# A hybrid decoder layer on one core: another order of row tiles in the prologue, earlier bias and weight loads ahead of the experts, and a rearranged last expert

## Chip, core and metric

The kernel runs on 1 core of a Trainium2 chip. The metric is the device time of one execution in microseconds (us), given as the median of the runs. TensorE (PE) multiplies matrices into PSUM, which has eight banks of 512 float32 columns; VectorE (DVE), ScalarE (ACT) and GpSimd (POOL) compute; SyncE (SP) and POOL issue DMAs.

## The reference, cut to what matters

16 meta tokens are put ahead of 512 tokens of 1024 features. One layer follows, then a last RMSNorm, and the meta tokens are dropped. All in float32.

```python
h = concat([meta, x])                                  # 528 x 1024
z = rmsnorm(h, g_mix) @ w_in                           # 1024 x 8192, split in eight
a = conformer_conv_branch(zc_v, zc_g, ...)             # GLU, conv of 31 taps, LayerNorm, w_conv_out
r = hgrn2_branch(zq, zf, zi, zg, ...)                  # 8 heads, chunks of 128, w_rnn_out
h = h + (sigmoid(ga) * a + sigmoid(gb) * r) @ w_o
# MoE: 32 experts, each token goes to its top 4
gu  = x_e @ w_gu[e] + b_gu[e]                          # 1024 x 2048
hdn = (clip(up, -7, 7) + 1) * (min(gate, 7) * sigmoid(1.702 * gate))
y   = hdn @ w_dn[e] + b_dn[e]                          # 1024 x 1024
h   = h + sum over the 4 experts of gate_weight * y
out = rmsnorm(h, g_final)[16:]
```

## The kernel before, in words

Every engine runs a program of its own, and semaphores order them. Each big product is made of three matmuls on numbers split in a high part (ACT copies to the narrower type) and a low part (DVE subtracts): high x high, high x low, low x high. So a block of weights has to be loaded by SP, split by ACT and split by DVE before PE can use it.

**Prologue.** `ROW_TILES = (0, 1, NT, 2, 3)` is the order of the token tiles: tiles 0 and 1, the meta rows, tiles 2 and 3. For each, ACT finds the root of the mean square, the rows are scaled, PE turns them (`turn_row_tile`, L571), DVE multiplies by the gain into `u_fm` (`turned(p)`, L1419), ACT makes `u_hi` (`u_high`, L1024) and DVE makes `u_lo` (`u_low(p)`, L1426). DVE's order of these steps is written out by hand, with `mixer_low(0, 0)` (L1431), the low half of the first weights, among them. PE's first unit (`first_unit`, L703 to L705) is in two halves: the first needs the low parts of the first three tiles and those of the weights, the second needs all five.

**Mixer.** Eight heads, 64 units of w_in (L610) with the convolution and the recurrence beside them, then the two output matrices (L748) and w_o (`h_half`, L813 to L815, semaphore `wo_done`, eight counts). Routing is interleaved with w_o: POOL stores each row tile of the normed rows to DRAM (L491), PE counts ranks (`last_ranks`, L849 and L854) and makes the table of slots (`table_tile`, L860). `keep_busy(count)` (L888) issues matmuls whose results nothing reads.

**From w_o to the experts.** SP loads the first four units of expert 0's w_gate_up as soon as the last output matrix is used. It then waits for the first gather (`gathered`), asks for the biases (four DMAs), for units 4 to 7 and two units of expert 1, and waits for `bias_lo` before it goes on, because two weight buffers lie over `bias_raw`. ACT and DVE split the biases (L1316, L1804) between the units of expert 0. POOL gathers the 96 rows of an expert (L503), PE turns them (`turn_x`, L571), ACT and DVE split them (L1278, L1843).

**Experts.** An expert has 8 units for gate and up (96 matmuls of L914 to L916 and 4 for the bias, L929) and 4 for down (48 matmuls). Twelve raw buffers rotate, four for the high parts; `unit_used`, `hi_done` and `lo_done` pass units on. Expert 0 and the last one are written out, 1 to 30 are a loop. The down product of an expert runs behind the gate and up product of the next. At the last expert, PE does the whole down of expert 30, then turns the last hidden rows (`turn_h_last`), then does the last down. Results are scaled by the gate, and POOL adds them to h in DRAM by a scatter (L508).

**End.** `more_passes` repeats everything if an expert has more than 96 rows: five passes, each asked with a branch of its own, on every engine. Then DVE makes the gates per expert (L1943, L1945), PE turns them, ACT copies them, and PE multiplies them with the down biases (L1002, two matmuls for each of four row tiles). SP loads the four row tiles of h when the last scatter has landed (`all_scattered`, L429). For each tile DVE adds (L1959), ACT finds the root (L1370, L1373), DVE scales (`scaled`, L1950 and L1952), SP stores (L432).

## Time and profile before

| | us |
|---|---|
| median of 3 runs (lowest, highest) | 1825.62 (1823.47, 1828.5) |
| the profiled execution, its own time | 1822.19 |
| its span, first to last instruction | 1820.4 |
| PE busy | 1776.7 (98%) |
| DVE busy | 1575.4 (87%) |
| ACT busy | 1155.6 (63%) |
| POOL busy | 189.8 (10%) |
| share of the chain that ended last on PE | 88% |

The span has three stages: the prologue and the mixer up to about 640 us, the experts up to about 1793 us, and the end. An engine is idle between two instructions when the second waits; a row of the timeline names the idle time in brackets and what ended it. The matmuls are pipelined, so the start of one to the start of the next is what it costs.

### The profile page before, as it was taken

Reading aid. Unit: us, or ns where it says so; the run is one execution under the profiler, and the core shown is the slowest. Engines: PE = TensorE matmul, PEld = TensorE weight load, DVE = VectorE, ACT = ScalarE, POOL = GpSimd, SP = SyncE. Lnnn points to the kernel's source line nnn. Section 1 sums busy time; section 2 is a strip of 40 time slices with the busy share of each in tenths; the row PEclk is TensorE's granted clock in tenths of the full one; section 3 lists DMA queues with packets and bytes.
Section 4 is the critical chain, followed back from the end, with each engine's and each line's share of the span. In section 5 each row is a group of like instructions: output and inputs, shape, how many; then the busy total and the mean of one; then the engine's idle time right before and its main releaser. Section 6 shows DMA issues by size and latency. Waiting matters only on the chain.

```text
span 1820.4 us, 26674 instructions
## 1 busy us (share of the span) xinstructions
PE 1776.7 (98%) x9208; PEld 1496.4 (82%) x9208; DVE 1575.4 (87%) x1492; ACT 1155.6 (63%) x893; POOL 189.8 (10%) x172
## 2 busy tenths in 40 slices
PE   6999999999999989999999999999999999999996
PEld 6899998998768868788888888888888888888884
DVE  5898898988976378999999999999999999999994
ACT  5435555355553165777777777777777777777773
POOL 2000000000000010221111121121111112112000
PEclk9999999999999999999999999999999999999997
DMA  4222222222135259999999999999999999999973
GB/s 132 86 70 71 79 81 69 69 77 74 47 120 181 104 206 352 400 392 403 396 391 400 377 387 387 373 388 382 374 374 381 389 367 381 391 367 381 383 265 111
DMA packets 170386, 485.07 MB, mean 266 GB/s; under 512 B 12215, under 2 KB 94135, under 8 KB 137518
## 3 DMA queue, kind: packets, MB, share of 16 engines
q1 hardware_dynamic: 162606, 461.52, 66.7%
q0 software_dynamic: 7744, 23.08, 5.6%
q8 instruction: 22, 0.36, 0.1%
q14 instruction: 14, 0.11, 0.0%
HBM read 469.88 MB, written 18.87 MB: 268 GB/s over the span
## 4 chain that ended last, share of the span: by engine, by line
PE 88%; DVE 6%; DMA 3%; ACT 1%; issue 1%; SPq 0%; ACTq 0%; DVEq 0%; POOLq 0%
PE ps L914 18%; PE ps L610 18%; PE ps L916 18%; PE ps L915 18%; PE ps L571 3%; PE ps L748 2%; PE ps L638 2%; PE ps L929 2%; DMA raw_weights<-in_w_down_dram 1%; PE ps L813 1%; DVE mixer_weights_lo L1431 1%; PE ps L815 1%; PE ps L814 1%; PE ps L1002 1%; DVE conv_out_fm L1533 1%
## 5 line engine op out<-in xcount | busy, mean ns | idle before, releaser
L1837 DVE TENSOR_TENSOR weights_lo<-raw_weights,weights_hi 128x2048 fp32r<-128x2048 f32 x384 | 870.4, 2288 | 85.7 <-ACT weights_hi L1251 81.9
L1251 ACT ACTIVATE weights_hi<-raw_weights 128x2048 fp32r<-128x2048 f32 x384 | 733.7, 1918 | 238.2 <-PE ps L916 212.2
L914 PE MATMUL ps<-weights_hi,expert_rows_t_hi 128*128 128x512 f32 x1024 | 403.2, 394 | 5.4 <-DVE expert_rows_t_lo L1843 3.0
L916 PE MATMUL ps<-weights_hi,expert_rows_t_lo 128*128 128x512 f32 x1024 | 400.3, 391 | 0.0
L915 PE MATMUL ps<-weights_lo,expert_rows_t_hi 128*128 128x512 f32 x1024 | 400.2, 391 | 0.0
L914 PEld LDWEIGHTS ps<-weights_hi,expert_rows_t_hi 128*128 128x128 f32 x1024 | 193.3, 189 | 46.2 <-issue 3.6
L916 PEld LDWEIGHTS ps<-weights_hi,expert_rows_t_lo 128*128 128x128 f32 x1024 | 193.1, 189 | 40.4
L915 PEld LDWEIGHTS ps<-weights_lo,expert_rows_t_hi 128*128 128x128 f32 x1024 | 193.3, 189 | 39.2
L610 PE MATMUL ps<-u_hi,mixer_weights_hi 128*128 128x264 f32 (+1 forms) x752 | 206.8, 329 | 2.8 <-DVE q_fm L1464 2.0
L914 PE MATMUL ps<-weights_hi,hidden_t_hi 128*128 128x512 f32 x512 | 202.3, 395 | 2.4 <-DVE hidden_t_lo L1843 2.3
L610 PE MATMUL ps<-u_lo,mixer_weights_hi 128*128 128x264 f32 (+1 forms) x752 | 201.9, 322 | 0.0
L610 PE MATMUL ps<-u_hi,mixer_weights_lo 128*128 128x264 f32 (+1 forms) x752 | 201.6, 322 | 0.0
L916 PE MATMUL ps<-weights_hi,hidden_t_lo 128*128 128x512 f32 x512 | 199.5, 390 | 0.0
L915 PE MATMUL ps<-weights_lo,hidden_t_hi 128*128 128x512 f32 x512 | 199.3, 389 | 0.0
L1115 ACT ACTIVATE mixer_weights_hi<-mixer_weights 128x1024 fp32r<-128x1024 f32 x64 | 67.7, 1058 | 158.4 <-DMA mixer_weights<-in_w_in_dram 143.2
L1431 DVE TENSOR_TENSOR mixer_weights_lo<-mixer_weights,mixer_weights_hi 128x1024 fp32r<-128x1024 f32 x79 | 95.9, 1222 | 49.3 <-ACT mixer_weights_hi L1115 40.6
L610 PEld LDWEIGHTS ps<-u_hi,mixer_weights_hi 128*128 128x128 f32 x752 | 125.2, 188 | 15.2 <-DVE q_fm L1464 2.2
L610 PEld LDWEIGHTS ps<-u_lo,mixer_weights_hi 128*128 128x128 f32 x752 | 124.9, 188 | 11.5 <-issue 1.4
L610 PEld LDWEIGHTS ps<-u_hi,mixer_weights_lo 128*128 128x128 f32 x752 | 124.9, 188 | 10.9
L914 PEld LDWEIGHTS ps<-weights_hi,hidden_t_hi 128*128 128x128 f32 x512 | 96.2, 188 | 21.9 <-DVE hidden_t_lo L1843 2.5
L916 PEld LDWEIGHTS ps<-weights_hi,hidden_t_lo 128*128 128x128 f32 x512 | 96.1, 188 | 20.4
L915 PEld LDWEIGHTS ps<-weights_lo,hidden_t_hi 128*128 128x128 f32 x512 | 96.3, 188 | 19.0
(299 smaller groups left out, 2107.0 us busy)
## 6 DMA issues: line engine op xcount, KB each, us to landing
raw_weights<-in_w_gate_up_dram SPq DMA_DIRECT2D x256, 1024.0 KB, 9.1
raw_weights<-in_w_down_dram SPq DMA_DIRECT2D x128, 1024.0 KB, 8.9
mixer_weights<-in_w_in_dram SPq DMA_DIRECT2D x64, 512.0 KB, 4.1
mixer_weights<-in_w_conv_out_dram SPq DMA_DIRECT2D x8, 512.0 KB, 4.5
w_o_half<-in_w_o_dram SPq DMA_DIRECT2D x2, 2048.0 KB, 10.4
mixer_weights<-in_w_rnn_out_dram SPq DMA_DIRECT2D x7, 512.0 KB, 4.7
x_sb<-in_x_dram SPq DMA_DIRECT2D x4, 512.0 KB, 5.4
h_tm<-in_x_dram SPq DMA_DIRECT2D x1, 2048.0 KB, 16.4
```

The lines of the kernel that those rows point to most:

```text
L571: return pe.transpose(out, in_, ident[0:n, 0:n])
L610: last = mm(bank, lhsT=w[s % MW][:, k, :], rhs=t[:, k, tok], start=k == 0 and w is wm_hi and t is u_hi, stop=k == KD - 1 and w is wm_lo)
L638: last = mm(SC[bank][0:rows, (n % 2) * 256 + c * 64:(n % 2) * 256 + (c + 1) * 64].rearrange("p (b m) -> p b m", m=LEVELS[n]), lhsT=keys, r ...
L748: last = mm(ps[:, j % 4, :], lhsT=w[:, k, :], rhs=t[:, k * SEQ:(k + 1) * SEQ], start=k == 0 and w is w_high and t is hi, stop=k == KD - 1 ...
L914: mm(out, lhsT=hi[:, k, :], rhs=w_hi[:, s % SPL, w], start=start, stop=False)
L915: mm(out, lhsT=hi[:, k, :], rhs=w_lo[s % RAW][:, w], start=False, stop=False)
L916: return mm(out, lhsT=lo[:, k, :], rhs=w_hi[:, s % SPL, w], start=False, stop=stop)
L929: last = mm(ps[:, j, :], lhsT=sel_g[:], rhs=b_hl[:, j * 512:(j + 1) * 512], start=False, stop=True)
L1115: A(wm_hi[s % MW][:], wm[s % MW][:], ACT.Copy).then_inc(sem("mixer_hi"), 1)
L1251: A(w_hi[:, s % SPL, :], raw[s % RAW][:], ACT.Copy).then_inc(sem("hi_done"), 1)
L1431: TT(wm_lo[s % MW][:], wm[s % MW][:], wm_hi[s % MW][:].bitcast(F32), ALU.subtract).then_inc(sem("mixer_lo"), 1)
L1837: TT(w_lo[s % RAW][:], raw[s % RAW][:], w_hi[:, s % SPL, :].bitcast(F32), ALU.subtract).then_inc(sem("lo_done"), 1)
```

## The change

Three groups of edits.

**Prologue.** In DVE's order `turned(3)` moves ahead of `u_low(1)`, and `turned(4)` ahead of `u_low(3)`.

**From w_o to the experts.** SP asks for the biases right behind the first four units, and for units 4 and 5 when w_o is done; units 6 and 7 and those of expert 1 still wait for the first gather. `bias_raw` moves to a place that no weight buffer shares, and SP's wait for `bias_lo` goes. ACT splits the biases ahead of unit 2, DVE behind unit 0. `first_gates` also makes the gates per expert, from `by_choice`; PE turns them behind expert 0's gate matmuls, and ACT copies them behind the rows of expert 1. PE's `keep_busy(2)` and `keep_busy(1)` around the last ranks go, and `keep_busy(5)` behind the table becomes `keep_busy(6)`. The buffer `gate_act` goes: its values are written over `gate_sigmoid`.

**End.** PE turns the last expert's hidden rows in the middle of the down of expert 30, behind its second unit. They go to the buffers of the expert's input rows, and the last down goes to banks 0 and 1 of PSUM and doesn't wait for `y_ready`. ACT and DVE split the turned rows one unit earlier. The bias product of row tile i goes to the banks 2 * ((i + 1) % 4), and only the last tile waits for `all_scattered`. `more_passes` asks once whether any pass is needed.

```diff
-            with eng.Fori(1, PASSES) as r:
-                with eng.If(most > r * SLOTS):
+            with eng.If(most > SLOTS):
+                with eng.Fori(1, PASSES) as r:
                     one_pass(r)
...
@@ SyncE
-            sp.wait_ge(sem("gathered"), 16)
             for c in range(2):
                 sp.dma_start(b_raw[E * c:E * c + E, 0:2 * D], b_gate_up[0]).then_inc(sem("bias_landed"), 16)
                 sp.dma_start(b_raw[E * c:E * c + E, 2 * D:3 * D], b_down[0]).then_inc(sem("bias_landed"), 16)
-            for u in range(SPL, GU_U):
+            sp.wait_ge(sem("wo_done"), 2 * NT)
+            for u in range(SPL, SPL + 2):
+                load_unit(u, u, gu_src(0, u))
+            sp.wait_ge(sem("gathered"), 16)
+            for u in range(SPL + 2, GU_U):
                 load_unit(u, u, gu_src(0, u))
             for u in range(2):
                 load_unit(GU_U + u, GU_U + u, gu_src(1, u))
-            sp.wait_ge(sem("bias_lo"), 1)
...
@@ TensorE
-            keep_busy(2)
             last_ranks([NT - 1])
-            keep_busy(1)
...
-                    keep_busy(5)
+                    keep_busy(6)
...
                 last.then_inc(sem("slot_gates_done"), 1)
+                if isinstance(r, int):
+                    pe.wait_ge(sem("by_expert"), 1)
+                    for i in range(NT):
+                        last = tr(ps[0:2 * E, 4, i * P:(i + 1) * P], by_expert[:, i, :])
+                    last.then_inc(sem("by_expert_turned"), 1)
...
-                down(base + e - 1, unit - DN_U + e * STEP_U + GU_U, GU_U + GU_U)
+                down(base + e - 1, unit - DN_U + e * STEP_U + GU_U, GU_U + GU_U, range(2))
                 turn_h_last(base + e)
-                down(base + e, unit - DN_U + E * STEP_U, GU_U)
+                down(base + e - 1, unit - DN_U + e * STEP_U + GU_U, GU_U + GU_U, range(2, DN_U))
+                down(base + e, unit - DN_U + E * STEP_U, GU_U, bank=0, hi=xt_hi, lo=xt_lo)
+                pe.wait_ge(sem("y_ready"), base + E - 1)
...
-            pe.wait_ge(sem("by_expert"), 1)
-            for i in range(NT):
-                last = tr(ps[0:2 * E, 6, i * P:(i + 1) * P], by_expert[:, i, :])
-            last.then_inc(sem("by_expert_turned"), 1)
             pe.wait_ge(sem("by_expert_t"), 1)
             for i in range(NT):
+                if i == NT - 1:
+                    pe.wait_ge(sem("all_scattered"), 1)
                 for j in range(2):
-                    last = mm(ps[:, 2 * i + j, :], lhsT=by_expert_t[0:2 * E, i * P:(i + 1) * P],
+                    last = mm(ps[:, 2 * ((i + 1) % NT) + j, :], lhsT=by_expert_t[0:2 * E, i * P:(i + 1) * P],
...
@@ ScalarE
-            for u in range(2, SPL):
-                split_hi(16, u, u, first=True)
+            act.wait_ge(sem("bias_landed"), 64)
+            A(b_hl[0:64, :], b_raw[0:64, :], ACT.Copy).then_inc(sem("bias_hi"), 1)
+            split_hi(16, 2, 2, first=True)
...
                 gate_sigmoid(base, unit + GU_U)
                 xt_hi_out(base + 1)
+                if isinstance(r, int):
+                    act.wait_ge(sem("by_expert_turned"), 1)
+                    A(by_expert_t[0:2 * E, :], ps[0:2 * E, 4, :], ACT.Copy).then_inc(sem("by_expert_t"), 1)
...
-                for u in range(GU_U + SPL - 1, STEP_U + SPL - 2):
+                for u in range(GU_U + SPL - 1, GU_U + SPL + 1):
+                    peeled(first + u)
+                ht_hi_out(base + E - 1, xt_hi)
+                for u in range(GU_U + SPL + 1, STEP_U + SPL - 1):
                     peeled(first + u)
                 y_out(base + E - 2, E - 2, unit + PASS_U - DN_U)
-                ht_hi_out(base + E - 1)
...
@@ VectorE
             inverse_root(4)
+            turned(3)
             u_low(1)
             u_low(2)
             mixer_low(0, 0)
-            turned(3)
+            turned(4)
             u_low(3)
-            turned(4)
             u_low(4)
...
                 gates_by_choice()
+                dve.wait_ge(sem("by_choice"), 1)
+                for c in range(2):
+                    last = dve.reduce_sum(by_expert[:, :, c * E:(c + 1) * E],
+                                          by_choice[:].rearrange("p i k e -> p i e k"), AX_X)
+                last.then_inc(sem("by_expert"), 1)
...
-                for q in range(2):
-                    split_lo(unit + q, q)
+                split_lo(unit, 0)
+                if isinstance(r, int):
+                    bias_low()
                 xt_lo_out(base)
-                for q in range(2, SPL):
+                for q in range(1, SPL):
                     split_lo(unit + q, q)
...
-            dve.wait_ge(sem("y_ready"), E)
-            link(TT(oneh[:], oneh[:], gates[:].unsqueeze(3).to_broadcast([P, NT, TOPK, E]), ALU.mult))
-            for c in range(2):
-                last = dve.reduce_sum(by_expert[:, :, c * E:(c + 1) * E], oneh[:].rearrange("p i k e -> p i e k"), AX_X)
-            last.then_inc(sem("by_expert"), 1)
```

## Rows read from the trace of the kernel before

**Rows 1.** Stretches: busy us (and instructions) of each engine, TensorE's granted clock, DMA share, GB/s.

```profile
660.00:665.00 5.00, 5.00 (x12) 3.93 (x13) 4.90 (x6) 0.00 (x0) 0.37 (x1) 0.51 0.98 316
665.00:680.00 15.00, 13.86 (x61) 11.11 (x60) 9.83 (x6) 12.95 (x7) 0.00 (x0) 1.00 0.92 352
...
780.00:880.00 100.00, 100.00 (x472) 83.08 (x471) 93.02 (x53) 75.03 (x47) 16.42 (x12) 1.00 1.02 396
```

**Rows 2.** Timeline of the prologue: start, length, engine, instruction, idle before and releaser.

```profile
18.41 1.97 PE L571 MATMUL ps<-ident,x_sb 128*128 128x128 f32 x8 [1.39 <-ACT x_sb L1037]
...
19.53 1.22 DVE L1431 TENSOR_TENSOR mixer_weights_lo<-mixer_weights,mixer_weights_hi 128x1024 fp32r<-128x1024 f32 x1 [0.65 <-ACT mixer_weights_hi L1028]
...
20.81 0.59 PE L703 MATMUL ps<-u_hi,mixer_weights_hi 128*128 128x264 f32 x1 [0.43 <-DVE mixer_weights_lo L1431]
...
21.93 1.06 ACT L1024 ACTIVATE u_hi<-u_fm 128x1024 fp32r<-128x1024 f32 x1 [2.43 <-DVE u_fm L1419]
...
26.50 1.22 DVE L1426 TENSOR_TENSOR u_lo<-u_fm,u_hi 128x1024 fp32r<-128x1024 f32 x1 [1.12 <-ACT u_hi L1024]
...
27.78 0.39 PE L703 MATMUL ps<-u_hi,mixer_weights_hi 128*128 128x264 f32 x1 [2.71 <-DVE u_lo L1426]
```

**Rows 3.** PE's waits over the whole span: us, times, longest.

```profile
PE ps L610 <- DVE q_fm L1464: 2.0, 1, 2.0
```

**Rows 4.** Timelines of the engines from w_o to expert 1.

```profile
650.48 4.54 PE L888 MATMUL ps<-h_tm,ones 128*128 128x512 f32 x10
...
652.56 1.04 POOL L503 DMA_INDIRECT expert_rows<-u_rows,gather_rows  x1 [5.61 <-issue]
...
653.66 4.50 DVE L1837 TENSOR_TENSOR weights_lo<-raw_weights,weights_hi 128x2048 fp32r<-128x2048 f32 x2 [1.60 <-POOLq L535]
...
659.96 0.76 PE L914 MATMUL ps<-weights_hi,expert_rows_t_hi 128*128 128x512 f32 x1 [2.33 <-DVE expert_rows_t_lo L1843]
...
666.68 1.92 ACT L1251 ACTIVATE weights_hi<-raw_weights 128x2048 fp32r<-128x2048 f32 x1 [8.14 <-DMA raw_weights<-in_w_gate_up_dram]
...
672.16 2.76 ACT L1316 ACTIVATE bias_hi_lo<-bias_raw 64x3072 fp32r<-64x3072 f32 x1
...
674.95 3.35 DVE L1804 TENSOR_TENSOR bias_hi_lo<-bias_raw,bias_hi_lo 32x3072 fp32r<-32x3072 f32 x1 [0.37 <-ACT bias_hi_lo L1316]
...
680.81 0.50 PE L914 MATMUL ps<-weights_hi,expert_rows_t_hi 128*128 128x512 f32 x1 [1.95 <-DVE weights_lo L1837]
...
688.93 0.82 PE L571 MATMUL ps<-ident,expert_rows 96*128 96x96 f32 x8
...
692.72 0.47 PE L914 MATMUL ps<-weights_hi,expert_rows_t_hi 128*128 128x512 f32 x1 [0.30 <-DVE expert_rows_t_lo L1843]
```

**Rows 5.** DMA issues from 636 to 660 us: count, KB each, us to landing.

```profile
u_rows<-u_tm POOLq DMA_DIRECT2D x1, 512.0 KB, 2.9
```

**Rows 6.** Timelines of the engines at the last expert and the end.

```profile
1771.14 1.22 DVE L1872 SCALAR_TENSOR_TENSOR up_act<-gate_act,up_act 96x1024 f32<-96x1024 f32 x1
...
1781.93 0.50 PE L914 MATMUL ps<-weights_hi,hidden_t_hi 128*128 128x512 f32 x1 [2.32 <-DVE hidden_t_lo L1843]
...
1795.00 1.94 DVE L1945 TENSOR_REDUCE gates_by_expert<-one_hot 128x128 f32<-128x512 f32 x2
...
1796.98 1.28 ACT L1363 ACT_TABLE_LOAD   x1 [2.74 <-issue]
...
1799.01 14.02 PE L1002 MATMUL ps<-bias_hi_lo,gates_by_expert_t 64*128 64x512 f32 x16 [1.39 <-ACT gates_by_expert_t L1365]
...
1800.67 1.78 SPq L429 DMA_DIRECT2D final_rows<-h_rows_and_spare  x4
...
1804.09 1.22 DVE L1959 TENSOR_TENSOR final_rows<-final_rows,ps 128x1024 f32<-128x1024 f32 x1 [7.15 <-DMA final_rows<-h_rows_and_spare]
...
1813.14 1.22 DVE L1959 TENSOR_TENSOR final_rows<-final_rows,ps 128x1024 f32<-128x1024 f32 x1 [0.80 <-PE ps L1002]
...
1816.10 1.28 DVE L1952 SCALAR_TENSOR_TENSOR final_rows<-final_rows,rstd,g_final_bc 128x1024 f32<-128x1024 f32 x1
```

63 lines of the change are left out of this document (28 added, 35 removed).

## The prediction

> **What bounds the kernel now.** I read the busy times of the page first, then the chain that ended last, then PE's own list of waits, and then the timeline around each of those waits; the stretches gave the clock and the DMA list the landings. The reader is to see two things. In the loop over the experts PE is never idle: 100.00 us of matmuls in 100 us, at the full clock, while DVE is busy for 93 of them [rows 1]. Nothing can be won there without fewer matmuls, and whatever comes earlier ahead of the loop stays earlier behind it. So the change, which takes no product away, can only win where PE waits, where PE runs at its lower level, or behind the last product; there are three such places, one for each group of edits. A matmul of 512 columns costs 13.86/61 = 0.227 us at granted clock 1.00 (2.4 GHz) and 5.00/12 = 0.417 at 0.51 (1.2 GHz) [rows 1].
>
> **Prologue.** PE's first unit needs the low half of its weights (ends at 19.53 + 1.22 = 20.75) for its first half, and the last tile's u_lo (ends at 26.50 + 1.22 = 27.72) for its second. PE starts at 20.81, and ahead of 27.78 it waits for 2.71, so its first half ends at 25.07 [rows 2]. The wait comes from a chain of two tiles, each u_fm, u_hi, u_lo: ACT is idle for 2.43 while DVE makes u_fm, DVE for 1.12 while ACT makes u_hi (the rows show one of each; it happens twice). But tile 2 was turned before tile 3's turning began after 1.39 of idleness at 18.41, that is by 17.0, and tile 3 by 20.4. With the two moves DVE has work without a gap from 17.1: u_fm 1.2, u_lo of tile 1 1.2, of the meta rows (an eighth of the elements, put at 0.3), the weights 1.2, u_fm 1.2, u_lo twice 1.2: 24.6. The weights are ready 0.2 later than now, at 21.0, so the first half ends at 25.3, and the second follows at once, as 24.6 is earlier. Gain 27.78 - 25.3 = **2.5**. Ends: at most 2.7, the wait itself; at least 1.5, if each of the seven steps starts 0.15 late.
>
> **From w_o to expert 1.** Today the products of expert 0 take from 659.96 to 688.93, then 3.5 us of turning and gate matmuls follow to 692.42, then 0.30 of waiting; expert 1 starts at 692.72 [rows 4]. 100 matmuls, of which 12 at the low level [rows 1], would need 5.0 + 88 x 0.227 = 25.0 of those 29.0 us. The other 4.0 are a wait of 1.95 at 680.81 for a split, and another stretch at the low clock behind it. The split is late for two reasons, both in [rows 4]: ACT waited 8.14 for unit 4 from DRAM until 666.68, and then the biases took 2.76 of ACT and 3.35 of DVE between units 5 and 6. The change asks for units 4 and 5 ahead of the gather instead of behind it, puts the biases (0.75 MB) ahead of everything, and moves both splits.
>
> Its costs, step by step. *DVE.* Its chain starts at 653.66, behind the issue of the gather. It now does one split (4.50/2 = 2.25), the bias (3.35), then the low rows of expert 0: 653.66 + 5.60 = 659.26, against 658.16 for two splits today. From there PE started 1.80 later, part of it DVE's own wait for ACT; without that I put 1.35. That would be PE at 660.6. *keep_busy.* One of them costs 4.54/5 = 0.91 (the row counts two records each). Two stand ahead of the last ranks, on the way to the gather; taking them away gives between 0 and 1.8. I take 0.4, near the lower end, since they were there to run while DVE makes the ranks' input. PE then starts at 660.2, 0.25 later than now. *Units.* With 12 slow matmuls as today PE asks for unit 4 at 673.4 and then for one every 2.72. DVE, from 659.9: units 1 to 3 until 666.6, the gates (put at 1.4) and the two reductions for the end, moved here (1.94, [rows 6]), until 670.0, units 4 to 7 at 672.2, 674.5, 676.9 and 679.1. So every unit is 1 to 2.5 us early, and the moved reductions cost nothing; if that cover were gone they would cost up to 1.9. *PE.* 660.2 + 25.0 = 685.2, then 3.5, then the four new turnings, half of the eight that took 0.82: 0.4. Expert 1 starts at 689.1 to 689.2. Gain **3.5**. ACT's copy of the turned gates (shorter than the rows' own) falls while it waits for the slot gates today. SP's eight early issues fall where SP only waited; queued behind its new wait for w_o is nothing that was asked for earlier before. Ends: at least 1.6 (reductions uncovered), at most 5.8 (12 x 0.19 more if expert 0 starts at the full clock).
>
> The early units could meet POOL's last store of rows. It is issued at 652.56 - 5.61 - 0.53 = 646.4 and lands 2.9 later [rows 5], 3.2 ahead of the gather's issue. Two units are 2.1 MB, 5.3 us at the loop's 396 GB/s [rows 1], and start before the last rows are normed: 0 in the sum. Were all of them ahead of the store, it would land 2 us behind the time of today's gather: 2 at most.
>
> What speaks against the edit is the clock. Where three of them stood (2.7 us) PE now has little to do, and a matmul of 512 columns in plain float32 costs 0.91 at the high level [rows 4], but 14.02/8 = 1.75 at the end, where PE had waited [rows 6]. The Trainium skill, "TensorE: Matmul & The Clock Gate", section "HAM oscillation", says the same as a rule: gaps in PE's work send it back to half rate, and the work after a gap starts slow. By that rule the six would run slow, which is a rival below; by the row ahead of them, where keep_busy ran at 0.91 after short gaps, they don't. The sum goes by the latter.
>
> **End.** The last hidden rows are ready at 1771.14 + 1.22 = 1772.36. PE waited 2.32 for their split at 1781.93; the down of expert 30 ended, less 0.8 for the turning, at 1778.8, and its middle, 24 x 0.227 earlier, was at 1773.4, 1.0 after the rows are ready [rows 6]. So the turning there doesn't wait. Splitting the rows has 5.4 us of PE work as cover and needs under 2; the unit splits behind it, 2.25 each against 2.72 of PE, stay ahead. Gain **2.3**, and the last scatter goes 2.3 earlier too. If the cover failed, it would be 0.
>
> Behind it, DVE's additions are paced by PE's bias product: eight matmuls at 1.75 from 1799.01, the last addition at 1813.14, the last scaling from 1816.10 to 1817.38, the span's end 3.0 later. In the new order the product can start behind the last down, at 1790.8 and a branch (at most the 2.74 that ACT spent on five of them): six of them end by 1804.0, the last two by 1807.5. The rows of tile 0 land at 1804.1 - 2.3 = 1801.8. Then DVE does three additions (1.15 each), two scalings (0.16 and 1.28) and a first wait for ACT's root, put at 0.8: the last addition starts at 1808.9, with PE done. The tiles land one after another; the last is issued 1.3 behind the first, and 2.1 MB take 5.3: 1806. From the last addition to the scaling's end 4.24 as today: 1813.1, plus 3.0 is 1816.1: 4.3 less than 1820.4, of which **2.0** are the product's. Ends: 0, if landings pace the tail as PE does now; 3, if the scatter lands sooner. One branch for five: ACT saves up to 2.2 ahead of a table load that nobody waits for; PE has slack, and on POOL the scatter's flight covers it. 0 in the sum.
>
> **Sum.** 2.5 + 3.5 + 2.3 + 2.0 = 10.3 off the profiled execution: 1822.19 - 10.3 = 1811.9. The median stands 3.4 above that execution, so 1815.3 for a median.
>
> **Rivals.** *keep_busy(6) at the low level.* Six at 1.75 instead of 0.91 are 5.0 longer; today's five ended at 655.0 and PE turned the rows at 659.96 - 2.33 - 0.82 = 656.8, so 4 would show, and less, as DVE's bias split ends at 659 anyway: 2 to 4 lost, 1818.5. For: fewer matmuls ahead. Against: the gaps are short. *Prologue given back.* In head 0 PE waits once more for DVE's q_fm, 2.0 [rows 3], behind the convolution taps; if these were paced by something that doesn't move, 2.5 are lost: 1817.8. Against: DVE itself waits for PE's units before the taps. *The tail paced by landings:* 2.0 lost, 1817.3. *Slower.* PE stays at the low level through all of expert 0: 88 x 0.19 = 16.7 more, 1832. It decides from 54 slow matmuls more than today; at 12 in today's trace, behind a wait of 2.33, that is far off. *The change doesn't do what it says:* one of the engines' new orders waits for another (the biases on DVE ahead of expert 0's rows), and two of three gains are gone: 1822. *The loop slows,* since the gate is now written over its own input 32 times: an operation in place of that kind already takes 1.22 [rows 6], and DVE has 7 us in 100 to spare, so no.
>
> **Numbers.** A measurement of this kernel can tell about 0.3%, 5.5 us. The sum's case has 0.68 (1815.3); prologue given back 0.07, tail by landings 0.06, keep_busy slow 0.10 (half of it still over the bound), two gains gone 0.06, slower 0.03. Faster: 0.68 + 0.07 + 0.06 + 0.05 = 0.86; same 0.11; slower 0.03. Range: downwards all upper ends, 2.7 + 5.8 + 2.3 + 3 = 13.8, and 1.5 of the median's own spread: 1810. Upwards the rivals that lose two to five: 1821.
>
> **What would show it.** In the changed profile: PE's second half of the first unit with no wait; no wait for a split in expert 0 and at most one slow stretch there; ACT's split of unit 4 without a wait for DRAM; keep_busy at 0.91 each; expert 1 some 6 us earlier than now by the clock; no wait of PE ahead of the last down; additions at the end without a wait for PE. I am wrong if PE turns expert 0's rows later than now, if head 0 swallows the 2.5, or if the four tiles' landings still set the last addition.

## The result and the profile after

The changed kernel takes 1808.85 us in the median of four runs (1808.38 to 1810.52), the kernel before, run beside it, 1824.55 (1823.46 to 1828.5). The ratio is 0.9911, with a 95% interval of 0.9899 to 0.9923: 15.7 us less by the medians, 16.2 by the ratio (14.0 to 18.4 by its interval). The forecast was 1815.3 with a range of 1810 to 1821, so the direction held and the gain was half again as large as forecast; the measured time lies below the range. The profiled execution took 1808.57 (span 1806.8), against 1822.19 before: 13.6 us less, where the sum had 10.3. So the forecast, 6.4 too high, missed in two parts: 3.3 in the profile, and 3.1 in the distance from the profile to the median, which was put at 3.4 and came out as 0.3.

Timeline of the prologue after (columns as in [rows 2]):

```profile
18.42 1.97 PE L572 MATMUL ps<-ident,x_sb 128*128 128x128 f32 x8 [1.38 <-ACT x_sb L1043]
...
19.55 1.22 DVE L1437 TENSOR_TENSOR mixer_weights_lo<-mixer_weights,mixer_weights_hi 128x1024 fp32r<-128x1024 f32 x1
...
20.69 1.22 DVE L1425 TENSOR_TENSOR u_fm<-ps,params_fm 128x1024 f32<-128x1024 f32 x1
...
20.83 0.59 PE L704 MATMUL ps<-u_hi,mixer_weights_hi 128*128 128x264 f32 x1 [0.44 <-DVE mixer_weights_lo L1437]
...
21.83 2.44 DVE L1432 TENSOR_TENSOR u_lo<-u_fm,u_hi 128x1024 fp32r<-128x1024 f32 x2
...
24.89 0.29 PE L704 MATMUL ps<-u_hi,mixer_weights_hi 128*128 128x264 f32 x1
```

DVE goes from one piece to the next without a wait, and PE's second half begins at 24.89 with no idle time in brackets, where it began at 27.78 behind a wait of 2.71 in [rows 2].

Timelines from w_o to expert 1 after, which answer to [rows 4]:

```profile
647.64 7.17 PE L889 MATMUL ps<-h_tm,ones 128*128 128x512 f32 x12
...
649.73 1.04 POOL L504 DMA_INDIRECT expert_rows<-u_rows,gather_rows  x1 [5.73 <-issue]
...
653.15 3.35 DVE L1815 TENSOR_TENSOR bias_hi_lo<-bias_raw,bias_hi_lo 32x3072 fp32r<-32x3072 f32 x1
...
656.53 0.96 DVE L1854 TENSOR_TENSOR expert_rows_t_lo<-ps,expert_rows_t_hi 128x768 fp32r<-128x768 f32 x1
...
657.85 0.59 PE L913 MATMUL ps<-weights_hi,expert_rows_t_hi 128*128 128x512 f32 x1 [2.38 <-DVE expert_rows_t_lo L1854]
...
662.52 1.93 ACT L1257 ACTIVATE weights_hi<-raw_weights 128x2048 fp32r<-128x2048 f32 x1 [4.35 <-PE ps L915]
...
665.36 2.14 DVE L1809 TENSOR_REDUCE gates_by_expert<-gates_by_choice 128x128 f32<-128x512 f32 x2
...
686.02 0.47 PE L913 MATMUL ps<-weights_hi,expert_rows_t_hi 128*128 128x512 f32 x1
```

The six of keep_busy take 7.17, which is 1.2 each: part of them ran at the low level. DVE makes the low half of expert 0's rows right behind its bias split, at 656.53, without a wait. Expert 0 starts 2.11 earlier than in [rows 4], and expert 1 6.70 earlier: ACT's split of unit 4 (662.52) waits for PE and no longer for DRAM, and there is no wait for a split and no second stretch at the low level behind 657.85.

Timelines of the end after, which answer to [rows 6]:

```profile
1768.07 0.94 DVE L1854 TENSOR_TENSOR expert_rows_t_lo<-ps,expert_rows_t_hi 128x768 fp32r<-128x768 f32 x1
...
1781.93 1.11 ACT L1300 ACTIVATE expert_out<-ps,gate_of_slot 96x1024 f32<-96x1024 f32 x1 [7.96 <-PE ps L915]
...
1782.24 5.41 PE L1008 MATMUL ps<-bias_hi_lo,gates_by_expert_t 64*128 64x512 f32 x12 [0.34 <-issue]
...
1789.50 2.06 PE L1008 MATMUL ps<-bias_hi_lo,gates_by_expert_t 64*128 64x512 f32 x4 [1.84 <-POOLq L563]
...
1792.87 2.39 DVE L1963 TENSOR_TENSOR final_rows<-final_rows,ps 128x1024 f32<-128x1024 f32 x2 [16.58 <-DMA final_rows<-h_rows_and_spare]
...
1799.56 1.22 DVE L1963 TENSOR_TENSOR final_rows<-final_rows,ps 128x1024 f32<-128x1024 f32 x1
...
1802.51 1.28 DVE L1955 SCALAR_TENSOR_TENSOR final_rows<-final_rows,rstd,g_final_bc 128x1024 f32<-128x1024 f32 x1
```

The bias product begins 0.3 behind the last down, six of its eight matmuls take 0.9 each (two records to each) and not 1.75, and it is over before the first addition, which waits for the rows' landing alone. No later addition waits for PE either.

**Where the 13.6 us are.** Five marks cut the span of each profile: the start of the last row tile's logits on PE (A, from the span's start), POOL's issue of the first gather (B), the first `gate_sigmoid` on ACT (C1), the fourth (C2), the last (L), the end of the span (D). The table gives the length of each stretch in us, each one the difference of two starts in a trace (the last one runs to the end of the span, which is known to 0.1), for all profiles of this study; the labels are those of the experiments below.

| kernel | A | B | C1 | C2 | L | D | span |
|---|---|---|---|---|---|---|---|
| before | 644.53 | 8.03 | 36.57 | 99.16 | 979.80 | 52.31 | 1820.4 |
| after | 641.59 | 8.14 | 32.70 | 97.24 | 979.80 | 47.33 | 1806.8 |
| e5, after again | 642.43 | 8.14 | 32.59 | 97.24 | 979.81 | 47.19 | 1807.4 |
| e1, prologue alone | 641.40 | 11.00 | 36.62 | 100.86 | 979.81 | 53.71 | 1823.4 |
| e2, middle alone | 644.65 | 8.13 | 32.72 | 97.27 | 979.81 | 53.92 | 1816.5 |
| e3, end alone | 646.99 | 9.70 | 37.10 | 98.75 | 979.81 | 47.95 | 1820.3 |
| e4, no wait for biases | 646.13 | 11.31 | 35.05 | 99.35 | 979.80 | 53.96 | 1825.6 |
| e6, turning alone | 644.93 | 9.71 | 34.71 | 101.33 | 979.81 | 49.81 | 1820.3 |
| e7, bias product alone | 646.32 | 8.02 | 36.76 | 97.62 | 979.81 | 51.47 | 1820.0 |
| e8, before with waits filled | 642.43 | 11.31 | 34.39 | 99.39 | 979.81 | 52.37 | 1819.7 |
| e9, after with waits filled | 642.80 | 7.75 | 32.13 | 97.25 | 979.81 | 47.06 | 1806.8 |
| e10, after, units late | 641.62 | 8.13 | 32.63 | 98.01 | 979.81 | 47.30 | 1807.5 |
| e11, after, five branches | 641.19 | 8.25 | 33.80 | 97.27 | 979.81 | 47.58 | 1807.9 |
| e12, after, old idle work | 641.82 | 11.30 | 33.39 | 97.25 | 979.81 | 47.03 | 1810.6 |
| e13, idle work alone | 644.38 | 8.13 | 36.80 | 99.13 | 979.81 | 52.35 | 1820.6 |
| e14, biases alone | 646.14 | 9.58 | 33.68 | 98.88 | 979.80 | 53.92 | 1822.0 |
| e15, e9 with gates later | 642.04 | 8.75 | 31.11 | 97.50 | 979.81 | 47.29 | 1806.5 |

Between the two main profiles: A 2.94, B and C1 together 3.76, C2 1.92, D 4.98, and L, 28 experts long, no more than a hundredth: 13.6. The sum had 2.5, 3.5, nothing and 4.3 for them.

In C2 stands a gain that the sum did not have. Before, ACT waits for weights from DRAM in experts 1 to 3; after, it waits for PE alone. The waits of ACT there, of before (700 to 760 us) and of after (695 to 760 us), each with total, number and longest:

```profile
ACT weights_hi L1251 <- DMA raw_weights<-in_w_gate_up_dram: 7.2, 7, 2.8
ACT weights_hi L1251 <- PE ps L916: 4.8, 6, 0.9
ACT weights_hi L1251 <- DMA raw_weights<-in_w_down_dram: 3.7, 3, 2.2
```

```profile
ACT weights_hi L1257 <- PE ps L915: 13.6, 17, 0.9
ACT gate_sigmoid L1294 <- PE ps L928: 3.4, 2, 1.7
```

From one `gate_sigmoid` to the next it takes 36.55 and 35.33 in experts 2 and 3 before, 34.96 and 35.03 after, and 35.0 in every later expert of both. How much is lost there varies: in the eight profiles with the biases asked for late C2 is 97.6 to 101.3, in those with early biases 97.2 to 98.0, and 98.9 in e14.

### The profile page after: what moved, and what is told of

The parts are those of the page before. It is cut to its first block, busy times and chain, and to the rows that moved or that the text cites. A ratio compares the mean times of both kernels' runs of the same rounds, so it can differ in the third digit from the quotient of the medians.

```text
span 1806.8 us, 26565 instructions
## 1 busy us (share of the span) xinstructions
PE 1766.3 (98%) x9204; PEld 1493.8 (83%) x9204; DVE 1574.2 (87%) x1491; ACT 1155.6 (64%) x893; POOL 182.6 (10%) x172
## 4 chain that ended last, share of the span: by engine, by line
PE 90%; DVE 6%; DMA 1%; ACT 1%; issue 1%; SPq 0%; POOL 0%; POOLq 0%; DVEq 0%
PE ps L913 19%; PE ps L915 19%; PE ps L914 19%; PE ps L611 17%; PE ps L572 3%; PE ps L749 2%; PE ps L639 2%; PE ps L928 2%; DVE mixer_weights_lo L1437 1%; DVE conv_out_fm L1539 1%; DVE conv_odd_taps L1539 1%; PE ps L814 1%; PE ps L816 1%; PE ps L815 1%; PE ps L833 0%
## 5 line engine op out<-in xcount | busy, mean ns | idle before, releaser
L913 PE MATMUL ps<-weights_hi,expert_rows_t_hi 128*128 128x512 f32 x1040 | 408.7, 393 | 2.4 <-DVE expert_rows_t_lo L1854 2.4
L915 PE MATMUL ps<-weights_hi,expert_rows_t_lo 128*128 128x512 f32 x1040 | 406.1, 391 | 0.0
L914 PE MATMUL ps<-weights_lo,expert_rows_t_hi 128*128 128x512 f32 x1040 | 405.7, 390 | 0.0
L913 PE MATMUL ps<-weights_hi,hidden_t_hi 128*128 128x512 f32 x496 | 195.9, 395 | 0.0
L915 PE MATMUL ps<-weights_hi,hidden_t_lo 128*128 128x512 f32 x496 | 193.4, 390 | 0.0
L914 PE MATMUL ps<-weights_lo,hidden_t_hi 128*128 128x512 f32 x496 | 193.4, 390 | 0.0
L1437 DVE TENSOR_TENSOR mixer_weights_lo<-mixer_weights,mixer_weights_hi 128x1024 fp32r<-128x1024 f32 x79 | 95.7, 1219 | 49.5 <-ACT mixer_weights_hi L1121 40.7
L611 PEld LDWEIGHTS ps<-u_hi,mixer_weights_hi 128*128 128x128 f32 x752 | 125.3, 189 | 14.5 <-DVE q_fm L1470 1.6
L914 PEld LDWEIGHTS ps<-weights_lo,hidden_t_hi 128*128 128x128 f32 x496 | 93.2, 188 | 18.4
L913 PEld LDWEIGHTS ps<-weights_hi,hidden_t_hi 128*128 128x128 f32 x496 | 93.2, 188 | 18.4
## 6 DMA issues: line engine op xcount, KB each, us to landing
w_o_half<-in_w_o_dram SPq DMA_DIRECT2D x2, 2048.0 KB, 10.3
```

Of the source, the lines that this page charges most:

```text
L611: last = mm(bank, lhsT=w[s % MW][:, k, :], rhs=t[:, k, tok], start=k == 0 and w is wm_hi and t is u_hi, stop=k == KD - 1 and w is wm_lo)
L913: mm(out, lhsT=hi[:, k, :], rhs=w_hi[:, s % SPL, w], start=start, stop=False)
L914: mm(out, lhsT=hi[:, k, :], rhs=w_lo[s % RAW][:, w], start=False, stop=False)
L915: return mm(out, lhsT=lo[:, k, :], rhs=w_hi[:, s % SPL, w], start=False, stop=stop)
L1437: TT(wm_lo[s % MW][:], wm[s % MW][:], wm_hi[s % MW][:].bitcast(F32), ALU.subtract).then_inc(sem("mixer_lo"), 1)
```

## The experiments

Each batch ran on one chip with the kernel before beside it, whose median differed between batches (1823.98, 1826.04, 1824.97, 1825.72); so the ratios count. All intervals are 95%.

**e1 to e4: the three groups alone, and one wait.** e1 is the prologue's order:

```diff
-            u_low(1)
-            u_low(2)
-            mixer_low(0, 0)
             turned(3)
-            u_low(3)
+            u_low(1)
+            u_low(2)
+            mixer_low(0, 0)
             turned(4)
+            u_low(3)
             u_low(4)
```

> Only the prologue's new order on VectorE, everything else as before. The prediction's sum says 2.5 us less; the reading of the two traces says 3.0 (the first unit ended 30.96 before and 27.83 after, and 0.6 of what is won is lost and won again on the way to w_o). Theory that the missing 2 us of the medians lie in the prologue: 5 less. Rival (prologue given back in head 0): 0 to 0.5 less.

Measured: 1823.02, ratio 0.9989 (0.9979 to 0.9999), about 2.0 less (0.2 to 3.8). That rules out the 5; the 2.5, the 3.0 and the rival's upper end are all inside. The profile has the gain (A 641.40), and loses it again in B, C2 and D, which this edit doesn't touch.

e2 takes from the change's diff the hunks of SP, of keep_busy, of the splits between w_o and expert 1 and of the buffers that these need:

```diff
+            sp.wait_ge(sem("wo_done"), 2 * NT)
+            for u in range(SPL, SPL + 2):
+                load_unit(u, u, gu_src(0, u))
             sp.wait_ge(sem("gathered"), 16)
...
-            sp.wait_ge(sem("bias_lo"), 1)
```

> Only the group between w_o and expert 1 (biases first, units 4 and 5 behind w_o, the splits moved, keep_busy 6 behind the table instead of 2 + 1 + 5, the bias's raw buffer moved, so that SP no longer waits for the biases' low half; gate written in place). The prediction's term says 3.5 us less. The reading of the traces says 3.75 up to expert 1 and 1.9 more in experts 2 and 3, 5.6 in all. Theory that the medians' other 2 us come from here, as a loss of before that varies from run to run: 7 to 8 less, and a spread of the times below 2 us where before has 5.

Measured: 1819.68, ratio 0.9979 (0.9970 to 0.9989), 3.8 less (2.0 to 5.5): the 3.5 is inside, the 5.6 just outside, the 7 to 8 ruled out. Its profile has the whole of the gain in C1 and C2 (32.72 and 97.27, as after), but times of this kernel still range from 1818.27 to 1824.11, so what varies is not in this stretch alone.

e3 takes the hunks of the end: the down in two parts with the turning between them, the product early, one branch.

```diff
-                down(base + e - 1, unit - DN_U + e * STEP_U + GU_U, GU_U + GU_U)
+                down(base + e - 1, unit - DN_U + e * STEP_U + GU_U, GU_U + GU_U, range(2))
                 turn_h_last(base + e)
-                down(base + e, unit - DN_U + E * STEP_U, GU_U)
+                down(base + e - 1, unit - DN_U + e * STEP_U + GU_U, GU_U + GU_U, range(2, DN_U))
+                down(base + e, unit - DN_U + E * STEP_U, GU_U, bank=0, hi=xt_hi, lo=xt_lo)
...
+                    pe.wait_ge(sem("by_expert"), 1)
+                    for i in range(NT):
+                        last = tr(ps[0:2 * E, 4, i * P:(i + 1) * P], by_expert[:, i, :])
```

> Only the end's group (last hidden rows turned in the middle of the down before, last down to other banks, the gates by expert turned early and the bias product behind the last down, one branch around the extra passes; gate written in place). The prediction's terms say 2.3 + 2.0 = 4.3 us less, with the branch at nothing. The reading of the traces says 2.6 + 2.4 = 5.0. Theory that the medians' other 2 us come from the end: 7 less. The two reductions for the gates by expert now stand in VectorE's work of expert 0 in its old order, behind the gates: if they are not covered there, up to 1.9 are lost again.

Measured: 1819.59, ratio 0.9970 (0.9958 to 0.9981), 5.5 less (3.5 to 7.7): in line with 5.0, but it can't tell 4.3, 5.0 and 7 apart.

e4 tests SP's wait, which held it until 678.3 before:

```diff
-        b_raw = at("bias_raw", [3 * D], F32, C0 + 32768)
+        b_raw = at("bias_raw", [3 * D], F32, W0 + 20480)
...
-            sp.wait_ge(sem("bias_lo"), 1)
```

> Of the whole change only this: the raw biases lie in another buffer (and the gate is written in place to make room), and SP no longer waits for the biases' low half ahead of expert 1's units 2 and 3. Theory A (this wait held SP until 678.3 us, its stores of the rows then ran until 713.9, and the weights of experts 2 and 3 came late): 1.9 us less by the profile, up to 4 by the medians if this is also what varies from run to run, and the periods of experts 2 and 3 fall from 36.55 and 35.33 to 35.0. Theory B (the loop's loss comes from expert 0's late weights and PE's late start, whatever SP waits for): 0, and the periods stay. The prediction's own account: 0.

Measured: 1824.57, ratio 1.0002 (0.9992 to 1.0013). Theory A falls: experts 2 and 3 take 36.69 and 35.36 with the wait gone, and ACT still waits for DRAM (700 to 762 us):

```profile
ACT weights_hi L1249 <- DMA raw_weights<-in_w_gate_up_dram: 6.9, 6, 2.8
ACT weights_hi L1249 <- PE ps L914: 6.7, 7, 1.9
ACT weights_hi L1249 <- DMA raw_weights<-in_w_down_dram: 1.9, 2, 1.2
```

**What these four profiles show beside their edits.** Two waits that the prediction read in one execution have a second price that this execution didn't show. PE in the prologue of e3, whose order there is that of before, behind a wait for u_lo of 2.20:

```profile
27.90 0.59 PE L702 MATMUL ps<-u_hi,mixer_weights_hi 128*128 128x264 f32 x1 [2.20 <-DVE u_lo L1434]
28.29 0.42 PE L703 MATMUL ps<-u_lo,mixer_weights_hi 128*128 128x264 f32 x1
...
31.15 0.37 PE L704 MATMUL ps<-u_hi,mixer_weights_lo 128*128 128x264 f32 x1
31.36 0.28 PE L702 MATMUL ps<-u_hi,mixer_weights_hi 128*128 128x264 f32 x1
```

and at the last down of e2, whose end is that of before:

```profile
1776.41 0.50 PE L913 MATMUL ps<-weights_hi,hidden_t_hi 128*128 128x512 f32 x1 [2.32 <-DVE hidden_t_lo L1840]
...
1777.22 0.63 PE L913 MATMUL ps<-weights_hi,hidden_t_hi 128*128 128x512 f32 x1
...
1780.20 0.58 PE L914 MATMUL ps<-weights_lo,hidden_t_hi 128*128 128x512 f32 x1
1780.62 0.40 PE L915 MATMUL ps<-weights_hi,hidden_t_lo 128*128 128x512 f32 x1
```

A matmul that takes 0.28 or 0.39 takes 0.42 or 0.63 for some 3 us behind the wait: in e2 the stretch from 1777.5 to 1780 has a granted clock of 0.50, the lower of its two levels (1.2 GHz). Such a stretch is called a low stretch here. Of eight profiles with the old prologue and nothing in its wait, four have it (e3, e4, e7, e14) and four don't (before, e2, e6, e13): A is 646.1 to 647.0 with it and 644.4 to 644.9 without. Of seven with the old turning and nothing in its wait, five have it (e1, e2, e4, e7, e14) and two don't (before, e13); where only this differs, D is 53.7 to 54.0 with it and 52.3 without. The Trainium skill has this as a rule, in "TensorE: Matmul & The Clock Gate", section "HAM oscillation": behind a gap that is long enough the work starts slow. Here one and the same gap, 2.32 to 2.33 at the last down, brought it in five of seven executions and not in the two others.

The times go with this. All 33 runs of before in this batch list their mean granted clock: at 0.991 five runs took 1820.7 to 1821.8, at 0.990 eight took 1822.3 to 1823.2, at 0.989 thirteen took 1822.5 to 1826.4, at 0.988 four took 1824.9 to 1828.8, at 0.987 three took 1826.2 to 1827.4. It is a tendency and not a rule: in the next batch one run at 0.991 took 1826.3. The profiled execution of before, from which every price of the prediction came, has 0.991: it lies at the low end of the times, and has no low stretch in the prologue, ahead of the gather or at the last down. That of after has 0.993, as have two of its three other runs; most of that rise is the tail, where the granted clock is low for the last 22.3 us before and for the last 15.5 after.

**e5 to e8: the whole again, the end's two parts, and idle work in two waits.** e5 is the changed kernel, with no edit.

> The changed kernel once more, beside the single parts on the same chip. The three groups alone gave ratios 0.9989, 0.9979 and 0.9970, which is 11.3 us; the whole gave 15.7 of four runs against four. If the groups add up, the ratio is 0.9938 (1812.7). If they work on each other (each wait that is left lets a stretch at the low clock follow it in some executions, and only the whole takes three of them away), it stays near 0.991, the mean granted clock stays at 0.992 where before and the groups have 0.989 to 0.991, and the times stay within 2 to 3 us of each other where before ranges over 8.

Measured: 1809.35, ratio 0.9912 (0.9896 to 0.9927), times from 1809.15 to 1809.68 where before ranges from 1823.67 to 1829.4. The first batch's groups add up to 11.3 with intervals of about 2 each, so the times alone do not prove that the groups work on each other; the table shows how they can.

e6 takes the first five changed lines of e3's diff with what belongs to them, e7 the last three with theirs; the product waits there for the last `y_out`, whose bank it writes:

```diff
+                if i == 1:
+                    pe.wait_ge(sem("y_ready"), E)
```

> Only the turning of the last hidden rows in the middle of the down before, with the last down into other banks. The prediction's term: 2.3 us less, the traces: 2.6. Theory of the clock (behind this wait of 2.33 the last down ran at the low level for some 3 us in three of four profiles that have the wait, though not in the profile of before, which the prediction read): 3.5 less, and no low stretch in the last down. Rival (the wait alone is the price): 2.3 to 2.6.

Measured: 1821.79, ratio 0.9979 (0.9970 to 0.9988), 3.8 less. The interval holds 2.6 and 3.5. By the table D falls to 49.81, 2.5 below the D of before without a low stretch and 4.1 below that with one; e6, e3 and the changed kernel have none there.

> Only the bias product off the tail's path: gates by expert summed and turned in expert 0, the product right behind the last down, the gate written in place to make room; the turning of the last hidden rows and the five branches as before. The prediction's term: 2.0 us less, the traces: 2.4. Rival (the landings of the rows pace the tail, or the two reductions in expert 0 aren't covered in the old order of its splits): 0 to 0.5 less.

Measured: 1821.78, ratio 0.9973 (0.9964 to 0.9982), 4.9 less. D is 51.47 with a last down at the low level, 2.4 below 53.9: the trace's size. The rest of the 4.9 is not where this edit works (C2 is 97.62 here, below all others with late biases) and stays unexplained. With e6 and e7 in place of e3 the parts add up to 14.5, near the whole, so whether the groups work on each other stays open.

e8 moves nothing and gives PE idle work in two waits:

```diff
+                    for n in range(9 if c == 0 else 0):
+                        mm(ps[:, 6, 0:P], lhsT=ones[:], rhs=ones[:], start=True, stop=True)
...
                 last.then_inc(sem("h_turned"), 1)
+                for n in range(8):
+                    mm(ps[:, 2, 0:P], lhsT=ones[:], rhs=ones[:], start=True, stop=True)
```

> The kernel before, with nothing moved; only idle work of PE is put into two of its waits: nine plain float32 products of 128 columns between the two halves of the prologue's first unit (a wait of 2.7), eight behind the turning of the last hidden rows (a wait of 2.3). Their results go nowhere. Theory of the clock: the work behind both waits then runs at the full level in each execution; that spares about 1.5 us in half the executions in the prologue and 1.3 in three of four at the last down, 1.7 less in all, and the mean granted clock rises from 0.989 to 0.990 or 0.991. Rival (the low stretches come whatever PE does in these waits, or belong to other places): 0, same clock.

Measured: 1821.58, ratio 0.9977 (0.9968 to 0.9986), 4.2 less, 2.6 at least; the mean clock of its runs is 0.9899 against 0.9887. The rival falls: idle work alone, with nothing moved, saves time. PE behind the two waits:

```profile
27.62 0.39 PE L703 MATMUL ps<-u_hi,mixer_weights_hi 128*128 128x264 f32 x1 [1.19 <-DVE u_lo L1430]
27.85 0.28 PE L704 MATMUL ps<-u_lo,mixer_weights_hi 128*128 128x264 f32 x1
...
1781.16 0.50 PE L916 MATMUL ps<-weights_hi,hidden_t_hi 128*128 128x512 f32 x1 [0.51 <-DVE hidden_t_lo L1847]
1781.50 0.39 PE L917 MATMUL ps<-weights_lo,hidden_t_hi 128*128 128x512 f32 x1
```

Both start at the full level, and D is 52.37, as without a low stretch. The gain is larger than the 1.7 expected. In this profile the wait for q_fm in head 0 is 0.31 where [rows 3] have 2.0, and a wait of 0.8 to 1.7 for mixer weights near 526 that before, e2 and e6 have is missing; that is why A is 642.43, 2.1 below the A of before without a low stretch. Whether the idle work did that or other landings, one profile can't say, so not all of the 4.2 need be the clock's at the two places.

**e9 to e12: taking single edits back, and filling what is left.**

```diff
+            fill(4)
             last_ranks([NT - 1])
+            fill(2)
...
                 turn_x(base)
+                if isinstance(r, int):
+                    keep_busy(2)
```

That is e9, with five more idle products in head 0; `fill(n)` is n products of 128 columns.

> The changed kernel with idle work of PE put into the waits that are left: five float32 products of 128 columns ahead of the unit of head 0 that waits 1.4 to 1.7 for q_fm, four and two of them in the waits of 1.27 and 0.87 of the last row tile's routing, and two plain float32 products of 512 columns behind the turning of expert 0's rows, in a wait of 2.4 to 2.6. Theory of the clock: keep_busy then costs 0.91 each instead of 1.2 and expert 0 starts at the full level, where now 8 products take 0.63 instead of 0.4; 1.5 to 2 us less than the changed kernel, a ratio to the kernel before of 0.990, no low stretch between 640 and 665. Rival (the low level there does not come from these waits): no change against the changed kernel, 0.9912.

Measured: 1808.65, ratio 0.9909 (0.9894 to 0.9925): no change that can be told, though the 0.990 of the theory is inside the interval too. Its clock is full from 640 to 665, as the theory wanted. In its profile B and C1 together are 39.9 where the changed kernel has 40.7 and 40.8, and A is later by 0.4 and 1.2. PE, which starts expert 0 at the full level, waits for DVE twice:

```profile
658.67 0.47 PE L921 MATMUL ps<-weights_hi,expert_rows_t_hi 128*128 128x512 f32 x1 [1.31 <-DVE expert_rows_t_lo L1864]
...
670.56 0.50 PE L921 MATMUL ps<-weights_hi,expert_rows_t_hi 128*128 128x512 f32 x1 [0.76 <-DVE weights_lo L1858]
```

e10 asks for units 4 and 5 behind the gather again:

```diff
-            sp.wait_ge(sem("wo_done"), 2 * NT)
-            for u in range(SPL, SPL + 2):
-                load_unit(u, u, gu_src(0, u))
             sp.wait_ge(sem("gathered"), 16)
-            for u in range(SPL + 2, GU_U):
+            for u in range(SPL, GU_U):
```

> The changed kernel with units 4 and 5 asked for behind the gather again, as before; the biases stay early. The prediction held that ScalarE's wait of 8.14 for unit 4 (until 666.68) made PE's wait and the low stretch in expert 0. Theory of the backlog (the loop's 36.5 and 35.3 in experts 2 and 3 come from weights asked for too late, not from what SP waits for): ScalarE waits for unit 4 from DRAM again, PE waits some 2 in expert 0, experts 2 and 3 take over 35.0 again, in all 3 to 5 us more than the changed kernel, a ratio of 0.993 to 0.994. Rival (the biases moved ahead of everything did it): 0.9912 to 0.9918, and periods of 35.0.

Measured: 1808.96, ratio 0.9911 (0.9896 to 0.9926). The expected loss isn't there. ACT's split of unit 4 waits for PE as in the changed kernel, and C1 is 32.63. Only experts 2 and 3 show the later request, 35.34 and 35.39, with waits of ACT (695 to 765 us):

```profile
ACT weights_hi L1254 <- DMA raw_weights<-in_w_gate_up_dram: 8.3, 8, 2.4
ACT weights_hi L1254 <- PE ps L912: 5.3, 7, 0.9
ACT weights_hi L1254 <- DMA raw_weights<-in_w_down_dram: 3.7, 3, 2.2
```

So the two units are worth 0.8 in C2. What held unit 4 back in [rows 4] was the biases' own transfer, which stood between the gather and unit 4. SP's first request behind the gather is at 656.66 before, and unit 4 is asked for at 658.42, behind the biases, and lands 8.2 later, 10.0 behind that first request. In e10 unit 4 is itself the first request, at 653.98, and lands 4.7 later (e14, below: 5.0). SP's first request and unit 4 of before, and unit 4 of e10 (the last two columns are KB and us to landing):

```profile
656.66 0.33 SPq L396 DMA_DIRECT2D bias_raw<-in_b_gate_up_dram  x1
...
raw_weights<-in_w_gate_up_dram SPq DMA_DIRECT2D x1, 1024.0 KB, 8.2
```

```profile
raw_weights<-in_w_gate_up_dram SPq DMA_DIRECT2D x1, 1024.0 KB, 4.7
```

e11 puts five branches back in place of one.

```diff
-            with eng.If(most > SLOTS):
-                with eng.Fori(1, PASSES) as r:
+            with eng.Fori(1, PASSES) as r:
+                with eng.If(most > r * SLOTS):
```

> The changed kernel with five branches around the extra passes, as before, instead of one. The prediction puts the one branch at nothing: a ratio of 0.9912. Rival (in the new tail PE's bias product, ScalarE's table load and POOL's release of the rows all start behind the branches, and SP's loads of the rows behind POOL's): up to 2 us more than the changed kernel, 0.9922.

Measured: 1809.59, ratio 0.9916 (0.9902 to 0.9929): not to be told from none. The product's first matmuls stand behind 3.71 of branches in its profile, and DVE's first addition starts for PE and not for DRAM, but D is 47.58, 0.2 to 0.5 more than in the other kernels with the new end and one branch.

e12 restores the old idle work:

```diff
+            keep_busy(2)
             last_ranks([NT - 1])
+            keep_busy(1)
...
-                    keep_busy(6)
+                    keep_busy(5)
```

> The changed kernel with the old idle work: keep_busy of 2 and 1 around the last ranks and 5 behind the table, instead of 6 behind the table. The prediction took 0.4 as gain for taking the three away (bounds 0 and 1.8). Theory of the clock: with them the stretch from 644 to 652 runs at the full level, keep_busy costs 0.91 instead of 1.2, and expert 0 starts at the same time or up to 0.8 earlier: 0 to 1 us less than the changed kernel. Rival (they stand on the way to the gather, and the split of the biases follows it): 0.4 to 1.8 more.

Measured: 1811.12, ratio 0.9921 (0.9908 to 0.9935), 1.5 to 2.5 more than the three other kernels of the batch, where the rival had 0.4 to 1.8; four of its five runs lie above every run of e9 and e10. So the rival held, by a mechanism of the clock. PE and POOL in e12, and the two idle products ahead of the ranks in before:

```profile
645.82 3.58 PE L889 MATMUL ps<-h_tm,ones 128*128 128x512 f32 x4
...
653.12 1.03 POOL L504 DMA_INDIRECT expert_rows<-u_rows,gather_rows  x1 [8.89 <-issue]
```

```profile
646.88 1.96 PE L888 MATMUL ps<-h_tm,ones 128*128 128x512 f32 x4
```

The two ahead of the ranks take 3.58 and not 1.96 as in the profile of before: they stand at the low level, on the way to the gather. B is 8.0 in two of nine profiles with this idle work, 9.6 to 9.7 in three and 11.0 to 11.3 in four, and it follows the clock: the mean granted clock between the last logits and the gather is 1.00 in the two, 0.82 in the three and 0.69 or 0.70 in the four. Those stretches in before, e3 and e12 (columns as in [rows 1]):

```profile
644.53:652.56 8.03, 7.90 (x47) 5.06 (x48) 5.48 (x21) 6.53 (x7) 0.53 (x2) 1.00 0.16 65
```

```profile
646.99:656.69 9.70, 9.57 (x47) 5.88 (x48) 5.48 (x21) 8.20 (x8) 0.53 (x2) 0.82 0.14 54
```

```profile
641.82:653.12 11.30, 11.17 (x47) 7.37 (x48) 5.47 (x21) 8.53 (x7) 0.53 (x2) 0.70 0.39 160
```

With the idle work behind the table alone (after, e2, e5, e10, e11, e13) the clock there is only 0.6 to 0.7, and yet B is 8.1 to 8.3: PE at the low level no longer holds the gather up. In e15, which has other idle work there, B is 8.75.

**e13 to e15: what was still open.** e13 is the diff of e12 turned round, on the kernel before. e14 does the biases' part alone on the kernel before (with the buffers this needs), the units behind the gather and the old idle work:

```diff
-            sp.wait_ge(sem("gathered"), 16)
             for c in range(2):
                 sp.dma_start(b_raw[E * c:E * c + E, 0:2 * D], b_gate_up[0]).then_inc(sem("bias_landed"), 16)
...
+            sp.wait_ge(sem("gathered"), 16)
             for u in range(SPL, GU_U):
...
+            act.wait_ge(sem("bias_landed"), 64)
+            A(b_hl[0:64, :], b_raw[0:64, :], ACT.Copy).then_inc(sem("bias_hi"), 1)
```

> The kernel before with one edit: the idle work around the last ranks (2 + 1) is taken away, and 6 stand behind the table instead of 5. The prediction's term: 0.4 us less. Theory of the way to the gather: in executions where PE is at its low level there, the three stand on the way to the gather and make it 1.7 to 3.3 later; on the mean of the profiles seen so far 1.9. So 1.5 to 2 us less, the time from the start of the last logits to the gather's issue 7.8 to 8.3 in its profile, and fewer times at the upper end. Rival (what is won there is lost again, as unit 4 comes from DRAM no earlier): 0 to 0.4.

Measured: 1823.64, ratio 0.9997 (0.9986 to 1.0008): by the ratio nothing; the interval, 2.6 less to 1.5 more, holds the 1.5 to 2 expected and the rival. B is 8.13 as expected, and C1 36.80. B and C1 together are 44.6 and 44.8 in the two profiles with the old idle work, late biases and B at 8.0, 44.9 here, and 44.4 to 47.6 in the five where B is longer. So a late gather costs between nothing and 3 by the first sigmoid, and this edit's worth by itself is not settled; that unit 4 and the biases then set the end of expert 0 is argued and not shown.

> The kernel before with the biases asked for first and their two splits moved ahead (and the buffers this needs), but with units 4 to 7 behind the gather and the idle work as before. Theory of the biases (e10: the units' place is worth nothing much): the wait of 1.6 to 3.2 for a split in expert 0 and the low stretch behind it are gone, and experts 2 and 3 lose at most 0.8 instead of 1.5 to 4; from the gather's issue to the fourth sigmoid 130.5 instead of 134 to 137; 3.5 to 4.5 us less. Rival (the group's gain needs the early units, as the prediction's account of ScalarE's wait for unit 4 has it): 0 to 1.5, with a wait for unit 4 in the profile.

Measured: 1822.65, ratio 0.9984 (0.9975 to 0.9993), 2.9 less, between the two expectations. In its profile ACT's split of unit 4 waits 5.95 for PE and not for DRAM, PE has no wait for a split in expert 0, experts 2 and 3 take 34.99 and 35.00; C1 and C2 are 132.6 together, against 135.7 before and 129.9 after, with a low stretch of PE in expert 1 that the others don't have. So the mechanism is the biases' place, which is both their transfer and their two splits; how the two share it, and the size, are not settled closer.

> The changed kernel with the idle work of e9 in its waits, and the gates with the two reductions moved on VectorE from behind unit 3's split to behind unit 7's. Theory (in e9 expert 0 was set by VectorE: PE waited 0.76 for a split at 670.56): this wait is gone, and with it 0.8 us: 1808, a ratio of 0.9905 where the changed kernel has 0.9912. Rival (expert 0 is set by PE's start alone): no change against e9, 0.9909.

```diff
-                if isinstance(r, int):
-                    first_gates()
...
+                for q in range(SPL + 2, GU_U):
+                    split_lo(unit + q, q)
+                if isinstance(r, int):
+                    first_gates()
```

Measured: 1807.82 (1807.60 to 1808.21), ratio 0.9897 (0.9882 to 0.9913): the quickest kernel of the study. POOL waits for the reductions besides. PE has no wait for a split in expert 0, and C1 is 31.11, 1.0 below e9, but B is as much above: the two together are 39.9 in both, so the profile shows no gain there. Its interval overlaps that of the changed kernel and that of e9, so that it beats either is not shown.

## Why the prediction was wrong, point by point

- **Prologue (2.5).** Right in mechanism: DVE without a gap, PE's second half without a wait, weights no later than before (20.77 where 21.0 was put). A gave 2.94. Head 0 swallowed nothing. In four of eight profiles the old order has A longer by 1.2 to 2.6 more, with the low stretch behind the old wait.
- **From w_o to expert 1 (3.5).** This is the first term that was mis-sized: 3.76 up to the first sigmoid and 1.92 behind it. Two of its steps failed. "Units" had the cause of ACT's late split in part wrong: with the biases early, asking for units 4 and 5 earlier gives nothing in expert 0 (e10); the biases' transfer was what stood ahead of unit 4 (e10, e14). And "whatever comes earlier ahead of the loop stays earlier behind it" was read from 780 to 880 us, where it holds to a hundredth; experts 1 to 3, where the loads were still behind, were not looked at. Taking away SP's wait for the biases alone changed nothing that can be told (e4).
- **keep_busy (0.4 of it, bounds 0 and 1.8).** The rival was half right: the six ran partly at the low level, but it did not set the start of expert 0, as DVE came to the rows' low half only at 656.53, behind its bias split. The 0.4 is not there in the profiled pair (B 8.03 before, 8.14 after): counted from the last logits, PE turns expert 0's rows and starts expert 0 0.8 later than before, where the sum had 0.25. That 8 of expert 0's matmuls are slow and not 12 gives it back. What the step missed is the price of the three that were taken away, which hangs on the clock: 1.5 to 3.3 of B in seven of nine profiles with them, part of it given back behind the gather.
- **Turning (2.3) and bias product (2.0).** Right in mechanism: 2.5 (e6) and 2.4 (e7) by the profiles, with no PE wait ahead of the last down or the additions. One price on the way was wrong: the product's matmuls were put at 1.75 each and six of them took 0.9, without effect, as the additions wait for the rows. The old turning's wait costs 1.4 to 1.7 more in five executions of seven.
- **One branch (0).** Nothing that can be told (e11).
- **The loop's gate in place (0).** L is 979.80 in both.
- **"The median stands 3.4 above that execution, so 1815.3".** This is the step that put the time outside the range: the 13.6 of the profile are within the 13.8 that the range allowed, but the distance from profile to median, for which it allowed 1.5, shrank by 3.1. The step carried the distance over as if it were a constant. Of the 3.1, 1.1 is the median of before itself, which a fourth run moved from 1825.62 to 1824.55; the other 2 go with low stretches that come behind PE's waits in some executions. The change takes the waits of the prologue and of the last down away and the idle products off the way to the gather: after, the median stands 0.3 above the profile, and the low stretches ahead of the gather and in expert 0 that are left are as long in after, e5 and e10. By terms, the profile's missing 3.3 us are 1.9 (experts 1 to 3) and 1.4 (four terms, 0.2 to 0.5 too small each). That the low stretches are the cause of the further 2 is supported by e8 for the prologue and the last down together, and by the clock and B in nine profiles and e12 for the gather; how the 2 us divide among the three is not settled.

## What to carry to other kernels

A wait of PE is worth its length plus what the clock does behind it, and one profiled execution shows only one draw of the second; look at the runs' spread and mean clock before a price is taken from one profile (here the profiled execution of before was among the quickest), and expect an edit that removes waits to shrink the spread too. Idle work that keeps PE at its level belongs off the path that everything waits for: in a wait it pays (e8), ahead of the gather it costs (e12). And a loop's steady stretch says nothing about its first rounds, where loads that started late are still catching up.
